# Queries and keys normalised and rotated during the input projection, with its seven slices reordered

## The edit

The slices are taken in the order 2, 3, 4, 5, 6, 0, 1, so that the columns of B and C are there first. VectorE squares B's columns during the fourth slice (n = 3), scales them during the fifth, squares C's during the sixth and scales and rotates C's during the seventh; B's rotation is spread over the fifth and sixth. The scratch tiles move to columns of `PR` that are not written yet and to the weight buffer not in use. ScalarE takes B's square roots in the projection loop, after its copy for slice 5, and C's after the loop. The barrier now stands after all of this.

```diff
@@ -29,6 +29,7 @@
 IN_COLS = 2576
 IN_SLICES = 7
 IN_W = IN_COLS // IN_SLICES
+IN_ORDER = (2, 3, 4, 5, 6, 0, 1)
 B_GROUPS, C_GROUPS = 10, 16
 
 
@@ -279,7 +280,10 @@
         vcb = HT[:, 384:512]
         vcc = HT[:, 512:768]
         H0 = 768
-        SQ = AR[:, W0:W0 + 1152]
+        bsq = PR[:, 3:5, 368:688]
+        csq = PR[:, 3:5, 368:624]
+        btmp = [PR[:, i, 368:688] for i in range(4)]
+        ctmp = [AR[:, A_WR + KD * IN_W + i * 256:A_WR + KD * IN_W + (i + 1) * 256] for i in range(4)]
         hsq = HT[:, H0:H0 + 512]
         b_s = HT[:, H0:H0 + 2080].rearrange("p (s i n) -> p s i n", s=2, i=2)
         b_et = HT[:, H0 + 2080:H0 + 2080 + 2048].rearrange("p (s i n) -> p s i n", s=2, i=2)
@@ -959,11 +963,69 @@
                 modulated(HTk, 0)
                 v.drain().then_inc(it_half, 1)
 
+                def lambdas():
+
+                    lam = ROWS[:, R_LAM:R_LAM + 128].rearrange("p (a b c) -> p a b c", a=2, b=2)
+                    tt(lamw[:, :].rearrange("p (a c) -> p a c", a=2), lam[:, :, 0, :], lam[:, :, 1, :], ALU.mult)
+                    v.drain()
+                    v.tensor_reduce(lamv[:, 0:2], lamw[:, :].rearrange("p (a c) -> p a c", a=2), AX_X, ALU.add)
+                    v.drain().then_inc(lam_dots, 1)
+                    v.tensor_scalar(sink8, ROWS[:, R_SINK:R_SINK + 8], 8.0, None, ALU.mult)
+
+                def b_squares(t):
+                    q = PR[:, t, BQ:BQ + 640].rearrange("p (a c) -> p a c", a=2)
+                    v.drain()
+                    tt(bsq, q, q, ALU.mult)
+                    v.drain()
+                    v.tensor_reduce(gss[:, t, 0:10].rearrange("p (a g) -> p a g", a=2),
+                                    bsq.rearrange("p a (g c) -> p a g c", c=64), AX_X, ALU.add)
+
+                def c_squares(t):
+                    q = PR[:, t, CQ:CQ + 512].rearrange("p (a c) -> p a c", a=2)
+                    v.drain()
+                    tt(csq, q, q, ALU.mult)
+                    v.drain()
+                    v.tensor_reduce(gss[:, t, 10:26].rearrange("p (a g) -> p a g", a=2),
+                                    csq.rearrange("p a (g c) -> p a g c", c=32), AX_X, ALU.add)
+
+                def reciprocals(g0, g1):
+
+                    gr_t.next(v)
+                    v.reciprocal(grinv[:, :, g0:g1], groot[:, :, g0:g1])
+                    v.drain()
+
+                def scaled(t, at, g0, g1, gain):
+                    n = {BQ: 640, CQ: 512}[at]
+                    x = PR[:, t, at:at + n]
+                    q = x.rearrange("p (g c) -> p g c", g=g1 - g0)
+                    tt(q, q, grinv[:, t, g0:g1].unsqueeze(2).broadcast_to([P, g1 - g0, n // (g1 - g0)]), ALU.mult)
+                    v.drain()
+                    tt(x, x, ROWS[:, gain:gain + n], ALU.mult)
+
+                def roped(t, at, ng, q, tab, scratch):
+                    n = ng * 4 * q
+                    x4 = PR[:, t, at:at + n].rearrange("p (g a b q) -> p g a b q", a=2, b=2, q=q)
+                    h1, h2 = x4[:, :, :, 0, :], x4[:, :, :, 1, :]
+
+                    def table(k):
+                        a = tab + k * 4 * 2 * q + (t - 1) * 2 * q
+                        return CON[:, a:a + 2 * q].rearrange("p (a q) -> p a q", a=2).unsqueeze(1)\
+                            .broadcast_to([P, ng, 2, q])
+                    tmp = [x.rearrange("p (g a q) -> p g a q", a=2, q=q) for x in scratch]
+                    v.drain()
+                    tt(tmp[0], h1, table(0), ALU.mult)
+                    tt(tmp[1], h2, table(1), ALU.mult)
+                    tt(tmp[2], h2, table(0), ALU.mult)
+                    tt(tmp[3], h1, table(1), ALU.mult)
+                    v.drain()
+                    tt(h1, tmp[0], tmp[1], ALU.subtract)
+                    tt(h2, tmp[2], tmp[3], ALU.add)
+
                 for n in range(IN_SLICES):
+                    c0 = IN_ORDER[n] * IN_W
                     for t in range(NT):
                         ps = V.take(v)
-                        V.give(tt(PR[:, t, n * IN_W:(n + 1) * IN_W], ps[:, 0:IN_W],
-                                  ROWS[:, R_BIN + n * IN_W:R_BIN + (n + 1) * IN_W], ALU.add))
+                        V.give(tt(PR[:, t, c0:c0 + IN_W], ps[:, 0:IN_W], ROWS[:, R_BIN + c0:R_BIN + c0 + IN_W], ALU.add))
                         if n == 0:
 
                             if t == 0:
@@ -976,61 +1038,37 @@
                             wi_h.next(v)
                             i = (n + 1) % 2
                             tt(WIL[i][:, :, :], WIR[i], WIH[i][:, :, :].bitcast(F32), ALU.subtract).then_inc(wi_split, 1)
-                barrier()
-
-
-                for t in range(NT):
-                    tt(SQ[:, 0:640], PR[:, t, BQ:BQ + 640], PR[:, t, BQ:BQ + 640], ALU.mult)
-                    tt(SQ[:, 640:1152], PR[:, t, CQ:CQ + 512], PR[:, t, CQ:CQ + 512], ALU.mult)
-                    v.drain()
-                    v.tensor_reduce(gss[:, t, 0:10], SQ[:, 0:640].rearrange("p (g c) -> p g c", c=64), AX_X, ALU.add)
-                    v.tensor_reduce(gss[:, t, 10:26], SQ[:, 640:1152].rearrange("p (g c) -> p g c", c=32), AX_X, ALU.add)
-                    v.drain()
-                v.drain().then_inc(group_squares, 1)
-
-                lam = ROWS[:, R_LAM:R_LAM + 128].rearrange("p (a b c) -> p a b c", a=2, b=2)
-                tt(lamw[:, :].rearrange("p (a c) -> p a c", a=2), lam[:, :, 0, :], lam[:, :, 1, :], ALU.mult)
-                v.drain()
-                v.tensor_reduce(lamv[:, 0:2], lamw[:, :].rearrange("p (a c) -> p a c", a=2), AX_X, ALU.add)
-                v.drain().then_inc(lam_dots, 1)
-                v.tensor_scalar(sink8, ROWS[:, R_SINK:R_SINK + 8], 8.0, None, ALU.mult)
+
+                        if n == 3:
+                            b_squares(t)
+                            if t == NT - 1:
+                                v.drain().then_inc(group_squares, 1)
+                        if n == 4:
+                            if t == 0:
+                                reciprocals(0, 10)
+                            scaled(t, BQ, 0, 10, R_GB)
+                            if t in (1, 2):
+                                roped(t, BQ, B_GROUPS, 16, C_RB, btmp)
+                        if n == 5:
+                            c_squares(t)
+                            if t < 2:
+                                roped(t + 3, BQ, B_GROUPS, 16, C_RB, btmp)
+                            if t == NT - 1:
+                                v.drain().then_inc(group_squares, 1)
+                                v.drain()
+                                lambdas()
+                        if n == 6:
+                            if t == 0:
+                                reciprocals(10, 26)
+                            scaled(t, CQ, 10, 26, R_GC)
+                            if t > 0:
+                                roped(t, CQ, C_GROUPS, 8, C_RC, ctmp)
+                            v.drain().then_inc(qk_ready, 1)
                 le_t.next(v)
                 tt(lamv[:, 2:3], lamv[:, 1:2], lamv[:, 0:1], ALU.subtract)
                 v.drain()
                 v.tensor_scalar(lamv[:, 3:4], lamv[:, 2:3], lam_init(layer), None, ALU.subtract)
-                gr_t.next(v)
-                v.reciprocal(grinv[:, :, :], groot[:, :, :])
-                v.drain()
-                for t in range(NT):
-                    qb = PR[:, t, BQ:BQ + 640].rearrange("p (g c) -> p g c", c=64)
-                    qc = PR[:, t, CQ:CQ + 512].rearrange("p (g c) -> p g c", c=32)
-                    tt(qb, qb, grinv[:, t, 0:10].unsqueeze(2).broadcast_to([P, 10, 64]), ALU.mult)
-                    tt(qc, qc, grinv[:, t, 10:26].unsqueeze(2).broadcast_to([P, 16, 32]), ALU.mult)
-                    v.drain()
-                    tt(PR[:, t, BQ:BQ + 640], PR[:, t, BQ:BQ + 640], ROWS[:, R_GB:R_GB + 640], ALU.mult)
-                    tt(PR[:, t, CQ:CQ + 512], PR[:, t, CQ:CQ + 512], ROWS[:, R_GC:R_GC + 512], ALU.mult)
-                    v.drain()
-                    if t > 0:
-                        for at, ng, q, tab in ((BQ, B_GROUPS, 16, C_RB), (CQ, C_GROUPS, 8, C_RC)):
-                            n = ng * 4 * q
-                            x4 = PR[:, t, at:at + n].rearrange("p (g a b q) -> p g a b q", a=2, b=2, q=q)
-                            h1, h2 = x4[:, :, :, 0, :], x4[:, :, :, 1, :]
-
-                            def table(k):
-                                a = tab + k * 4 * 2 * q + (t - 1) * 2 * q
-                                return CON[:, a:a + 2 * q].rearrange("p (a q) -> p a q", a=2).unsqueeze(1)\
-                                    .broadcast_to([P, ng, 2, q])
-                            tmp = [AR[:, W0 + i * 320:W0 + i * 320 + n // 2].rearrange("p (g a q) -> p g a q", a=2, q=q)
-                                   for i in range(4)]
-                            tt(tmp[0], h1, table(0), ALU.mult)
-                            tt(tmp[1], h2, table(1), ALU.mult)
-                            tt(tmp[2], h2, table(0), ALU.mult)
```

(19 more changed lines are left out.)

## The program it belongs to

```python
def mixer_inputs(h, p):
    B, T, _ = h.shape
    aq, ak, av, ao, ag, bq, bk, bv, cq, ck, cv = jnp.split(h @ p['w_in'] + p['b_in'], IN_SPLITS, axis=-1)
    mA = mlstm_prep(aq, ak, av, ag)
    qB = rms_norm(bq.reshape(B, T, B_QHEADS, B_HD), p['b_q_gain'])
    kB = rms_norm(bk.reshape(B, T, B_KVHEADS, B_HD), p['b_k_gain'])
    vB = bv.reshape(B, T, B_KVHEADS, B_HD)
    qC = rms_norm(cq.reshape(B, T, C_HEADS, 2, C_DH), p['c_q_gain'])
    kC = rms_norm(ck.reshape(B, T, C_HEADS, 2, C_DH), p['c_k_gain'])
    vC = cv.reshape(B, T, C_HEADS, C_DV)
    return mA, ao, (qB, kB, vB), (qC, kC, vC)
...
    qB = apply_axial_rope(qB, *rope_b)
    kB = apply_axial_rope(kB, *rope_b)
    out_b = banded_gqa_attention(qB.reshape(B, T, B_KVHEADS, B_GROUP, B_HD), kB, vB, ck_b, cv_b, p['b_sink'])
    qC = apply_axial_rope(qC, *rope_c)
    kC = apply_axial_rope(kC, *rope_c)
```

## Where the time went without the edit

| | before |
|---|---|
| median of three runs | 5256.97 us (5256.11 to 5258.43) |
| the profiled execution's own time | 5254.67 us |
| its span | 5252.9 us |
| TensorE busy | 4918.8 us (94%) |
| VectorE busy | 2883.0 us (55%) |
| ScalarE busy | 1609.4 us (31%) |
| GpSimd busy | 1221.0 us (23%) |
| mean granted TensorE clock | 0.931 |

### Profiler output for the unedited kernel

One profiled execution on the slowest core, in us unless ns is written; L12 is line 12 of the kernel. 1 busy time (PEld: TensorE's weight loads), 2 busy tenths in 40 slices (PEclk: granted clock), 3 DMA queues, 4 the chain that ended last, 5 costly groups with the idle time before them and its releaser, 6 DMA issues.

```text
span 5252.9 us, 71388 instructions
## 1 busy us (share of the span) xinstructions
PE 4918.8 (94%) x27494; PEld 4282.2 (82%) x27494; DVE 2883.0 (55%) x7150; ACT 1609.4 (31%) x2520; POOL 1221.0 (23%) x772
## 2 busy tenths in 40 slices
PE   8968789999999999999999686999999999999998
PEld 2946549999999998888829474599999999888887
DVE  1364632895555427777622746238945553377776
ACT  1134222333444422222211332223334443222222
POOL 0000000333222247422200000003332222574221
PEclk8966699999999999999999566999999999999999
DMA  6100011333444469888661001113334444698885
GB/s 262 58 8 1 34 60 52 123 121 113 159 164 157 158 212 310 299 294 296 218 232 58 8 1 57 53 52 120 121 113 157 164 158 166 224 310 298 298 294 206
DMA packets 275009, 812.58 MB, mean 155 GB/s; under 512 B 32008, under 2 KB 100104, under 8 KB 265224
## 3 DMA queue, kind: packets, MB, share of 16 engines
q1 hardware_dynamic: 190604, 525.10, 28.4%
q0 software_dynamic: 45056, 134.38, 7.4%
q10 hardware_dynamic: 39168, 151.01, 7.4%
HBM read 650.47 MB, written 159.91 MB: 154 GB/s over the span
## 4 chain that ended last, share of the span: by engine, by line
PE 90%; DVE 5%; DVEq 2%; ACT 1%; issue 1%; DMA 1%; SPq 0%; POOL 0%; ACTq 0%
PE sbank L489 11%; PE sbank L488 11%; PE sbank L490 11%; PE sbank L873 4%; PE sbank L876 4%; PE sbank L879 4%; PE vbank L873 4%; PE vbank L876 4%; PE vbank L879 4%; PE sbank L854 4%; PE vbank L514 3%; PE vbank L775 3%; DVE AR L919 2%; PE vbank L618 2%; PE vbank L554 2%; PE vbank L553 2%
## 5 line engine op out<-in xcount | busy, mean ns | idle before, releaser
L1747 POOL TENSOR_TENSOR UL<-AR,UH 128x1024 fp32r<-128x1024 f32 x256 | 626.5, 2448 | 3215.6 <-ACT UH L1519 3215.6
L488 PE MATMUL sbank<-HTH,UH 128*128 128x320 f32 x4096 | 1273.4, 311 | 15.2 <-POOL UL L1747 15.2
L489 PE MATMUL sbank<-HTL,UH 128*128 128x320 f32 x4096 | 1267.6, 309 | 0.0
L490 PE MATMUL sbank<-HTH,UL 128*128 128x320 f32 x4096 | 1267.4, 309 | 0.0
L488 PEld LDWEIGHTS sbank<-HTH,UH 128*128 128x128 f32 x4096 | 770.9, 188 | 15.5 <-issue 15.5
L489 PEld LDWEIGHTS sbank<-HTL,UH 128*128 128x128 f32 x4096 | 770.8, 188 | 0.0
L490 PEld LDWEIGHTS sbank<-HTH,UL 128*128 128x128 f32 x4096 | 770.5, 188 | 0.0
L1422 DVE TENSOR_SCALAR AR<-CON,AR 128x128 f32<-128x128 f32 x1024 | 320.8, 313 | 569.4 <-PE sbank L854 569.1
L1529 ACT ACTIVATE AR<-sbank 128x320 f32<-128x320 f32 x512 | 224.3, 438 | 1161.2 <-PE sbank L490 1161.1
L1710 ACT ACTIVATE VH<-AR 128x1024 fp32r<-128x1024 f32 x256 | 271.1, 1060 | 962.4 <-PE vbank L879 961.6
L1741 POOL DMA_INDIRECT AR<-in_v,AR x256 | 343.9, 1343 | 665.6 <-DVE AR L1315 626.3
(11 more groups left out here) (226 smaller groups left out, 7443.2 us busy)
## 6 DMA issues: line engine op xcount, KB each, us to landing
AR<-in_u SPq DMA_DIRECT2D x256, 512.0 KB, 3.2
AR<-in_v SPq DMA_DIRECT2D x256, 512.0 KB, 5.6
hidden<-AR ACTq DMA_DIRECT2D x256, 320.0 KB, 2.2
gates<-AR ACTq DMA_DIRECT2D x16, 4096.0 KB, 12.4
AR<-gates SPq DMA_DIRECT2D x64, 1024.0 KB, 8.3
AR<-hidden SPq DMA_DIRECT2D x256, 256.0 KB, 6.7
AR<-in_w_ada SPq DMA_DIRECT2D x24, 2048.0 KB, 8.4
AR<-in_w_in SPq DMA_DIRECT2D x14, 1472.0 KB, 6.2
```

Source lines behind the costliest of these rows:

```text
L488: pe.matmul(ps, UH[:, b, k, :], HTH[:, k, cols], start=(k == 0), stop=False)
L489: pe.matmul(ps, UH[:, b, k, :], HTL[:, k, cols], start=False, stop=False)
L490: ins = pe.matmul(ps, UL[:, b, k, :], HTH[:, k, cols], start=False, stop=(k == KD - 1))
L1747: g.tensor_tensor(UL[:, b % 2, :, :], UR[b % 2], UH[:, b % 2, :, :].bitcast(F32), ALU.subtract)\
```

## Forecast, written ahead of the run

TensorE was taken to bound the projection, VectorE the 55 us after it. Per layer, 59 us become 3.5 + 7 + 14 = 24.5, saving 34.5 us, 69 in all: 5257 - 69 = 5188 us, range 5164 to 5212.

## Measured

Run time went down by 1.3%.

The changed kernel takes 5187.12 us (median of four runs, 5185.79 to 5189.11), the kernel before 5256.54 us beside it. The ratio is 0.9871 with a 95% interval of 0.9853 to 0.9888: by the medians 69 us less, with 59 to 77 us inside the interval.

A forecast was written before the change was run, and what follows sets the result against it.

The forecast's parts named there:

- about 50 us of VectorE's work per layer: Queries and keys after the projection: 49.67 us of VectorE work moves under slices 3 to 6, some 72 of 80 us.
- VectorE's idle wait for the roots of B: In slice 4, roots come after ScalarE's copy of the next weight slice, some 10 us in; VectorE idles about 5 us.
- VectorE's tail after TensorE's last product: At the projection's end, VectorE finishes about 7 us after TensorE, per layer.
- Two late weight splits: In the projection's slices, two weight splits come late and stop TensorE for about 3.5 us together.
- Five tiles of transposes behind the barrier: Before attention, five tiles in a row, now exposed after the barrier, take 13 to 14 us; one took 3.04 us.
- The cache loads: Before attention, the loads, now issued after the moved barrier, fit under the five tiles of transposes.
- the 59 us: From the projection's end to attention's first product, per layer: 59 us become 3.5 + 7 + 14 = 24.5 us.
- The way to a slower kernel: Last two slices: VectorE's lag stops TensorE, halving its clock; 40 us more per layer, near 5268 us; chance of slower 0.04.

## Review

### Why the prediction was right

The prediction was 5188 us (5164 to 5212) and the kernel took 5187.12. The main cause is the one it named: of about 50 us of VectorE's work per layer, which TensorE used to wait for between projection and attention, 44 us now run under the projection's products (VectorE's busy time in the six slices after the first went from 33.05 to 77.22 us) and 6 us follow them. Two runs show that this makes the gain. With the new order of the slices alone the kernel took the same time as before (ratio 1.000). With the order and the late barrier but VectorE's work still after the last slice it was 13.8 us slower, with one wait of 54.83 us of TensorE; laying that work under the projection turned this into the 69 us gain.

That the sum came within 1 us is partly luck: its terms per layer were off, and attention, which the prediction left as it was, moved by about as much the other way.

- VectorE's idle wait for the roots of B, forecast as about 5 us from ScalarE's place of the root behind its weight copy: 4.61 us.
- VectorE's tail after TensorE's last product, forecast as about 7 us: 6.71 us.
- Two late weight splits stopping TensorE for 3.5 us together: one split came late and stopped TensorE for 1.30 us; the projection took 147.06 instead of 145.37 us in layer 0.
- Five tiles of transposes behind the barrier, forecast as 13 to 14 us from 3.04 us for one tile: 10.26 us to attention's first product in layer 0 and 11.00 us in layer 1. This is the mis-sized term that stands out. The 3.04 us belonged to a tile alone between idle stretches, at a granted clock of 0.50 while it ran. In a row, the 65 transposes of five tiles took 9.21 us in a stretch with clock 0.86; even after 54.83 us of idleness, in the kernel without the overlap, they took 9.96 us, at clock 0.50 over the first of them and 1.00 over the last. Where they followed the projection at once, at clock 1.00 throughout, they took 7.98 us. The page "TensorE: Matmul & The Clock Gate" of the Trainium skill (Part 1) calls the throttled state the default one, which activity releases. This case agrees: the clock was 0.54 over those idle 54.83 us and 0.79 over the transposes that followed.
- The cache loads, forecast to fit under the transposes, did so: the only wait right before attention's first product was 1.04 us for ScalarE's last copy.

Together the 59 us became 1.7 + 6.7 + 10.3 = 18.7 us in layer 0, not 24.5 (3.5 + 7 + 14), and the trace shows 40.0 and 39.3 us saved in the two layers from the projection's start to attention, 79.4 us in all. The span shrank by 68.0 us. Of the missing 11.4 us, 10.1 lie in attention, whose code did not change: it took 215.03 and 210.63 us instead of 206.58 and 208.95. A second trace of the changed kernel had the same short stretch and 219.33 and 219.06 us, at clock 0.62; reordering the slices alone, with attention's start as before the change, had 218.71 and 212.43 us. Attention therefore differs from trace to trace by as much as was lost. Loads at its start are not the reason. With the transposes not held at the barrier and all loads issued at least 3.1 us before attention began in layer 0, it took 221.50 us there and 208.06 in layer 1; and in none of the traced stages of attention is the DMA share above 0.00. Whether the change moves its mean stays open: the changed kernel's four stages average 216.0 us, those of the kernel before and of the reordering alone 211.7, in ranges that overlap (210.6 to 219.3 and 206.6 to 218.7).

The way to a slower kernel that the prediction named, stops of TensorE that halve its clock in the last slices, did not come about: the granted clock was 1.00 over the six slices after the first, with the 1.30 us stop among them.

### What to carry to other kernels

Where one engine works alone between two stages, look for an order of the earlier stage that finishes its inputs first, and sum the other engine's idle time there: here VectorE was busy for 64 of the 82 us of the last four slices, and what stayed visible was a 6.7 us tail and a 1.3 us stop. Look also at what the old order had hidden: a barrier moved behind the work exposed five tiles of transposes, about 8 us per layer that came back when TensorE and ScalarE no longer waited at that barrier. And price small TensorE work from rows at the granted clock it will have, in a row or alone: a tile of transposes took 3.04 us at clock 0.50 between waits and, five in a row at 1.00, 1.6 us.

### What the runs showed of the hardware

Attention, with the same instructions, took between 206.6 and 221.5 us in twelve traced stages of six executions. Its granted clock went with it in the main: 0.65 to 0.66 in the three shortest, 0.61 to 0.62 in the four longest. TensorE's busy time grew from 175 to 191 us and VectorE's stayed at 105. TensorE is busy there for 83 to 86% of the time, and its idle time was 30 to 33 us in eleven of the stages; so what differs is how long its products take. The twelfth, the first layer in the changed kernel's first trace, is the exception: 36 us idle, at clock 0.65, as in a stage of 208.1 us. So the clock, as the mean of a stage, does not account for every difference.

In the kernel before, TensorE stops in this stage 16 times for VectorE, up to 2.6 us each, and the clock keeps changing between its two levels (1.2 and 2.4 GHz). The line of its waits, and two stretches at either level:

```profile
PE vbank L618 <- DVE AR L1076: 26.7, 16, 2.6
```

```profile
366.00:368.00 2.00, 1.82 (x13) 0.99 (x11) 1.85 (x9) 0.69 (x3) 0.00 (x0) 1.00 0.00 0
372.00:374.00 2.00, 2.00 (x11) 1.08 (x9) 0.00 (x0) 1.59 (x5) 0.00 (x0) 0.50 0.00 0
```

No run set the clock by itself, so that it is the cause was not shown; but differences of 10 us either way in this stage have to be reckoned with when two traces are compared.
